# All depthwise-convolution taps of an encoder layer on one engine: POOL's share moved to DVE

## The chip, the cores and the metric

The kernel runs on one core of one Trainium2 chip. The metric is the device time of one execution in microseconds (us), as the median of several runs. The engines are named as the profile names them: PE (TensorE, matrix products), PEld (its weight loads), DVE (VectorE), ACT (ScalarE), POOL (GpSimd) and SP (which issues the DMAs of the loads and stores). Every engine works through its own list of instructions in order, and waits on semaphores for what the others make.

## The reference

One encoder layer, applied to a prompt of 1024 rows and to a sample of 512 rows, of width 1024:

```python
h = rms_norm(x, attn_norm_g)
proj = h @ w_in                      # q 512 | k 128 | v 128 | conv value 512 | conv gate 512
q = apply_rope(rms_norm(q, q_norm_g), cos, sin); k = apply_rope(rms_norm(k, k_norm_g), cos, sin)
attn = blocked_attention(q, k, v)    # 8 heads of 64, 2 k/v heads, no mask
u = cv * jax.nn.sigmoid(cg)
u = depthwise_conv(u, dw_w, width=31, centred) + dw_b
conv = jax.nn.silu(layer_norm(u, ln_g, ln_b))
mixed = jnp.concatenate([rms_norm(attn, attn_out_g), rms_norm(conv, conv_out_g)], axis=-1)
x = x + mixed @ w_out
x = x + expert_choice_ffn(rms_norm(x, ffn_norm_g), ...)   # 16 experts
```

The part that the change touches is the depthwise convolution: 512 channels, and 31 taps for each of them, along the rows.

## The kernel before

**Stages.** The kernel goes through the layer once: the input projection, first for the prompt (group g = 0, 1024 rows), then for the sample (g = 1, 512 rows); the split and the transposes of q and k; attention; the output projection with the router; and the 16 experts, which take most of the time. All of this is one stream per engine, written out by hand. Nothing plans it at run time.

**The projection.** w_in comes in chunks of 256 columns, 7 for each group, in the order `ORDER` (L55): glu 0, tok 0, glu 1, tok 1, glu 2, glu 3, tok 2. A glu chunk holds value and gate of one block of 128 conv channels, c = 0 to 3; a tok chunk holds q or k and v. Each weight is split into a high and a low part, ACT making the high one and DVE the low one (`split_wi`, L891, instruction L896), and PE multiplies them in three passes (L1301 to L1303). PE begins a chunk when its low part is there (`wi_l`). On DVE the order within a chunk is: the low part of the *next* chunk's weights, then the work on this chunk. For a glu chunk that is the product with the sigmoid of the gate (`gated_block`, L906), which writes u of channel block c to `conv[c+1]`; for a tok chunk it is, for each tile of 128 rows, the norms of the heads (`tok_step`, L917 to L928), after which POOL turns the heads (rotary embedding, L483 to L488). DVE may not write the normed heads of a tile before POOL is done with the tile two earlier (`rope_c`).

**The taps.** A tap is one instruction: `conv[c] = conv[c+1] shifted by k, times the tap's weight, plus conv[c]`, in place, 128 channels by 1024 rows for the prompt or by 512 for the sample (L869; the first of the 31, L866, writes the bias too). Each waits for the one before it. DVE's list `TAPS` (L270) holds the 124 prompt taps and then 93 of the sample's (channel blocks 1 to 3). `conv_run(n)` (L855) sets the next n of them into DVE's stream, wherever it is called: 6 after a gated block of the prompt from c = 1 on, 4 after one of the sample, 1 in each `tok_step` between the variance and the root (none in the prompt's last tok chunk), and 1 to 3 in each unit of attention (L1018 to L1022). The 31 sample taps of channel block 0, `POOL_TAPS` (L271), run on POOL after its last rotary instruction, each as two instructions (L499 multiplies into `tapped`, L501 adds), 61 in all with the first one (L496). DVE's first sample tap waits for all of them (`pool_tap`, L865).

**Attention.** 96 units (`UNITS`), one head by one tile of 128 queries: 64 of the prompt, with 1024 keys, then 32 of the sample, with 512. In each unit DVE takes the row maxima of the next unit's scores (L979, `max_unit`), ACT the exponentials (L652), PE transposes the probabilities (L1404), ACT copies them (L671), PE multiplies by v (L1417), and DVE scales the result of the unit before the last one (L987, L990). PE issues the scores (L1392) of unit u+1 before the transposes of unit u. From unit 64 on, the convolution's rows are transposed on PE (`conv_transposes`, L1421) and centred on DVE (`conv_rows`), one tile of 128 rows at each second unit; before the change every such tile waits for all taps of both engines, and for the last prompt unit's exponentials.

By this order DVE does 80 of the 124 prompt taps in the projection (28 of them in the sample's half) and 44 in units 0 to 28; its 93 sample taps take units 29 to 62.

Of the kernel before, what the change touches and what calls it, by code (L numbers as in the profile page):

```python
# [33 lines left out]
P = 128  # L34
# [54 lines left out]
def encoder_layer_kernel(nc, x_prompt, x_sample, w_in, w_out, w_router, w_gate, w_up, w_down,  # L89
# [17 lines left out]
    with ExitStack() as ctx:  # L107
# [3 lines left out]
        def in_region(stack, name, shape, dt):  # L111
            return stack.enter_context(nc.sbuf_tensor(name, shape, dt))
# [18 lines left out]
        with ExitStack() as region:  # L131
# [3 lines left out]
            with ExitStack() as ra:  # L135

                rot_c = in_region(ra, "rot_c", [P, 2, ROT_TILES, HD], F32)
                rot_s = in_region(ra, "rot_s", [P, 2, ROT_TILES, HD], F32)
                qn = in_region(ra, "qn", [P, 2, CCOLS], F32)
                q_turn = in_region(ra, "q_turn", [P, CCOLS], F32)  # L140
                sq = in_region(ra, "sq", [P, CCOLS], F32)
                tapped = in_region(ra, "tapped", [P, N_SAMPLE], F32)
                hstat = in_region(ra, "hstat", [P, 2, 3, 4], F32)
                hT_hi = in_region(ra, "hT_hi", [P, KD, N_PROMPT], F32R)
                hT_lo = in_region(ra, "hT_lo", [P, KD, N_PROMPT], F32R)
                wi_raw = in_region(ra, "wi_raw", [P, 2, KD // 2, CCOLS], F32)
                wi_hi = in_region(ra, "wi_hi", [P, 2, KD, CCOLS], F32R)
                wi_lo = in_region(ra, "wi_lo", [P, 2, KD, CCOLS], F32R)
                xin = in_region(ra, "xin", [P, 2, D], F32)
                sig_a = in_region(ra, "sig_a", [P, 512], F32)  # L150
# [77 lines left out]
        pr_glu = sem("pr_glu"); glu_sig = sem("glu_sig"); glu_u = sem("glu_u")  # L228
        pr_tok = sem("pr_tok"); t_sq = sem("t_sq"); t_ssq = sem("t_ssq"); t_var = sem("t_var"); t_std = sem("t_std")
        t_rstd = sem("t_rstd"); t_norm = sem("t_norm"); rope_a = sem("rope_a"); rope_b = sem("rope_b"); rope_c = sem("rope_c")  # L230
        v_ok = sem("v_ok"); conv_tap = sem("conv_tap"); pool_tap = sem("pool_tap"); pool_mul = sem("pool_mul")
        qk_hi = sem("qk_hi"); qk_lo = sem("qk_lo"); qk_T = sem("qk_T"); q_st_ok = sem("q_st_ok"); k_st_ok = sem("k_st_ok")
        scored = sem("scored"); s_max = sem("s_max"); s_exp = sem("s_exp"); pT = sem("pT"); pT_ok = sem("pT_ok")
        pv = sem("pv"); o_rec = sem("o_rec"); attn_ok = sem("attn_ok")
# [32 lines left out]
        half_no = [sum(HALVES[:n]) for n in range(len(UNITS) + 1)]  # L267


        TAPS = [(0, c, k) for c in range(NC_CONV) for k in range(CONV_K)] + [(1, c, k) for c in (1, 2, 3) for k in range(CONV_K)]  # L270
        POOL_TAPS = [(1, 0, k) for k in range(CONV_K)]  # L271

        def conv_operands(g, c, k):

# [177 lines left out]
        def _(pool):  # L452
# [15 lines left out]
            for n, (g, c, t) in enumerate(TOK_STEPS):  # L468
# [17 lines left out]
                pool.tensor_tensor(src, src, by_head(rot_c), ALU.mult).then_inc(rope_b, 1)  # L486
                pool.wait_ge(rope_b, n + 1)
                pool.tensor_tensor(dst, qn[:, n % 2, 0:w], q_turn[:, 0:w], ALU.add).then_inc(rope_c, 1)  # L488

            for w, (g, c, k) in enumerate(POOL_TAPS):  # L490
                out, u, tap = conv_operands(g, c, k)
                if w:
                    pool.wait_ge(pool_tap, w)
                if k == 0:
                    pool.wait_ge(glu_u, glu_no[g, c, 0] + 1)
                    pool.tensor_scalar(out, u, tap, colp[:, COL_BIAS + c:COL_BIAS + c + 1], ALU.mult, ALU.add  # L496
                                       ).then_inc(pool_tap, 1)
                else:
                    pool.tensor_scalar(tapped[:, :], u, tap, None, ALU.mult).then_inc(pool_mul, 1)  # L499
                    pool.wait_ge(pool_mul, w)  # L500
                    pool.tensor_tensor(out, out, tapped[:, :], ALU.add).then_inc(pool_tap, 1)  # L501

            pool.wait_ge(prompt_rows, 1)
            prompt_h_stored(pool)
# [347 lines left out]
        def _(dve):  # L852
            conv_done = [0]

            def conv_run(n):  # L855

                for w in range(conv_done[0], min(conv_done[0] + n, len(TAPS))):
                    g, c, k = TAPS[w]
                    out, u, tap = conv_operands(g, c, k)
                    if w:  # L860
                        dve.wait_ge(conv_tap, w)
                    if k == 0:
                        dve.wait_ge(glu_u, glu_no[g, c, GROUPS[g][2] // 512 - 1] + 1)
                        if g == 1:
                            dve.wait_ge(pool_tap, len(POOL_TAPS))  # L865
                        dve.tensor_scalar(out, u, tap, colp[:, COL_BIAS + c:COL_BIAS + c + 1], ALU.mult, ALU.add  # L866
                                          ).then_inc(conv_tap, 1)
                    else:
                        dve.scalar_tensor_tensor(out=out, in0=u, scalar=tap, in1=out, op0=ALU.mult, op1=ALU.add  # L869
                                                 ).then_inc(conv_tap, 1)  # L870
                    conv_done[0] = w + 1
# [27 lines left out]
            def gated_block(g, c, b):  # L899
# [6 lines left out]
                dve.tensor_tensor(conv[:, c + 1, base + PAD + b * 512:base + PAD + (b + 1) * 512],  # L906
                                  psum[:, glu_bank(n), :], sig_a[:, :], ALU.mult).then_inc(glu_u, 1)
                if c >= 1 or g == 1:
                    conv_run(6 if g == 0 else 4)

            def tok_step(g, c, t):
                n = tok_no[g, c, t]
# [6 lines left out]
                dve.wait_ge(t_ssq, n + 1)  # L919
                dve.tensor_scalar(hs[:, 0, :], hs[:, 2, :], 1.0 / HD, EPS, ALU.mult, ALU.add).then_inc(t_var, 1)  # L920
                if (g, c) != (0, 2):
                    conv_run(1)
                dve.wait_ge(t_std, n + 1)
                dve.reciprocal(hs[:, 2, :], hs[:, 1, :]).then_inc(t_rstd, 1)
                dve.wait_ge(t_rstd, n + 1)
# [86 lines left out]
            for u in range(NU):  # L1012
# [5 lines left out]
                sample_next = TAPS[min(conv_done[0], len(TAPS) - 1)][0] == 1  # L1018
                if u < PROMPT_UNITS:
                    conv_run(3 - (u % 4 == 0) if sample_next else 2 - u % 2)  # L1020
                else:
                    conv_run(len(TAPS))  # L1022
                if conv_tile_at(u) is not None:
# [274 lines left out]
        def _(pe):  # L1298
# [122 lines left out]
            def conv_transposes(t):  # L1421

                g = 0 if t < ROT_TILES else 1
                col = GROUPS[g][3] + PAD + (t - GROUPS[g][0]) * P
                pe.wait_ge(conv_tap, len(TAPS))
                pe.wait_ge(pool_tap, len(POOL_TAPS))
                pe.wait_ge(s_exp, PROMPT_UNITS)
                if t >= 2:
                    pe.wait_ge(c_cen, t - 1)
# [225 lines left out]
```

## Time and profile before

| | us |
|---|---|
| median of 3 runs | 2700.2 |
| the 3 runs | 2697.67, 2702.76, 2700.2 |
| the profiled execution, its own time | 2701.01 |
| its span, first to last instruction | 2699.0 |
| PE busy, of the span | 2561.4 (95%) |
| DVE busy | 1852.9 (69%) |
| ACT busy | 1394.8 (52%) |
| POOL busy | 392.6 (15%) |
| taps on DVE (L869), 210 instructions | 236.4 |

The mean granted clock of PE is 0.979 of full speed. The page gives shares of the whole span, most of which is the experts. What the taps touch lies in its first quarter, and there the stages have different limits, so the rows below are taken stage by stage. The matmul records are pipelined and their ends are modelled: a PE row of "all busy" says that PE had no gap, not that it worked at its peak. Times in a timeline count from the first instruction of the span.

### The profile page before, as it was taken

The numbers are of one execution on the slowest core, as the hardware profiler recorded it, in microseconds if no ns is written. First come the engines' busy times: TensorE is split into PE (matmuls) and PEld (weight loads), VectorE is DVE, ScalarE is ACT, GpSimd is POOL, SyncE is SP. The second block draws the span as 40 slices with busy tenths as digits, with TensorE's granted clock in tenths as the row PEclk, the third lists the DMA queues.
The fourth block names the chain that finished last, engine by engine and source line by source line (L and its number), as shares of the span: only waits on it lengthen the run. The fifth ranks groups of instructions, "written<-read, shape, count | busy, mean of one in ns | idle before, by whom it ended". The sixth has DMA issues, their size and how long they took to land.

```text
span 2699.0 us, 39954 instructions
## 1 busy us (share of the span) xinstructions
PE 2561.4 (95%) x15886; PEld 2349.4 (87%) x15886; DVE 1852.9 (69%) x2177; ACT 1394.8 (52%) x1686; POOL 392.6 (15%) x326
## 2 busy tenths in 40 slices
PE   6999799997897799999999999999999999999997
PEld 5888689986785789899898998989989899899996
DVE  5787899986348567666676666766667666676673
ACT  4224556667322356555565555655556555565553
POOL 3645790000000101011010110101101001010000
PEclk9999999998997899999999999999999999999998
DMA  5122000002233568677787787777768778777773
GB/s 152 33 63 86 9 1 1 1 1 95 94 117 125 187 226 254 218 259 241 227 254 229 242 249 231 251 221 259 248 224 257 227 240 256 227 248 227 243 245 106
DMA packets 348093, 477.37 MB, mean 177 GB/s; under 512 B 10000, under 2 KB 301200, under 8 KB 347792
## 3 DMA queue, kind: packets, MB, share of 16 engines
q1 hardware_dynamic: 340880, 449.74, 51.5%
q0 software_dynamic: 7040, 25.17, 3.8%
q8 instruction: 127, 2.08, 0.3%
q14 instruction: 46, 0.38, 0.0%
HBM read 449.71 MB, written 25.17 MB: 176 GB/s over the span
## 4 chain that ended last, share of the span: by engine, by line
PE 88%; DVE 5%; ACT 3%; issue 1%; DMA 1%; POOL 1%; SPq 0%; ACTq 0%; POOLq 0%; DVEq 0%
PE psum L1548 30%; PE psum L1550 13%; PE psum L1301 8%; PE psum L1302 8%; PE psum L1303 8%; PE psum L1417 5%; PE psum L1570 4%; PE psum L1571 4%; PE psum L1404 2%; PE psum L1392 2%; DVE conv L869 1%; ACT probs L652 1%; DVE wi_lo L896 1%; DMA xin<-in_x_prompt_dram 0%; PE psum L1533 0%
## 5 line engine op out<-in xcount | busy, mean ns | idle before, releaser
L1208 DVE TENSOR_TENSOR w_lo<-raw,w_hi 128x2048 fp32r<-128x2048 f32 x384 | 880.1, 2292 | 494.8 <-ACT w_hi L761 492.9
L1548 PE MATMUL psum<-xgT,w_hi 128*128 128x384 f32 x4096 | 1168.4, 359 | 2.4 <-issue 2.4
L1550 PE MATMUL psum<-xgT,w_lo 128*128 128x192 f32 x4096 | 1026.4, 251 | 0.0
L761 ACT CAST w_hi<-raw 128x2048 fp32r<-128x2048 f32 x384 | 733.3, 1910 | 332.8 <-PE psum L1571 332.8
L1550 PEld LDWEIGHTS psum<-xgT,w_lo 128*128 128x128 f32 x4096 | 783.7, 191 | 0.6
L1548 PEld LDWEIGHTS psum<-xgT,w_hi 128*128 128x128 f32 x4096 | 770.6, 188 | 3.5 <-issue 2.8
L537 POOL DMA_INDIRECT out_dram<-o_p,put_p x16 | 25.7, 1606 | 1541.8 <-ACT o_s L808 1541.8
L869 DVE SCALAR_TENSOR_TENSOR conv<-conv,colp 128x1024 f32<-128x1024 f32 (+1 forms) x210 | 236.4, 1126 | 4.0
L1301 PE MATMUL psum<-w_hi,hid_st 128*128 128x512 f32 x512 | 212.9, 416 | 0.0
L1570 PE MATMUL psum<-w_hi,hid_st 128*128 128x512 f32 x512 | 202.6, 396 | 0.0
L1571 PE MATMUL psum<-w_lo,hid_st 128*128 128x512 f32 x512 | 202.6, 396 | 0.0
L1302 PE MATMUL psum<-w_lo,hid_st 128*128 128x512 f32 x512 | 202.5, 396 | 0.0
L1303 PE MATMUL psum<-w_hi,hid_st 128*128 128x512 f32 x512 | 202.4, 395 | 0.0
L769 ACT COPY low_g<-psum 128x384 f32<-128x384 f32 x128 | 61.6, 481 | 253.7 <-PE psum L1550 253.7
L1417 PE MATMUL psum<-val,probs_T 128*128 128x128 f32 x1280 | 161.9, 278 | 7.1 <-ACT probs_T L671 5.3
L1417 PEld LDWEIGHTS psum<-val,probs_T 128*128 128x128 f32 x1280 | 151.2, 193 | 12.6 <-ACT probs_T L671 8.5
L772 ACT COPY low_u<-psum 128x384 f32<-128x384 f32 x128 | 61.2, 478 | 190.8 <-PE psum L1550 190.8
L671 ACT COPY probs_T<-psum 128x512 f32<-128x512 f32 x160 | 87.5, 588 | 110.8 <-PE psum L1404 110.8
L1570 PEld LDWEIGHTS psum<-w_hi,hid_st 128*128 128x128 f32 x512 | 96.2, 188 | 23.3
L1571 PEld LDWEIGHTS psum<-w_lo,hid_st 128*128 128x128 f32 x512 | 96.2, 188 | 23.2
L1301 PEld LDWEIGHTS psum<-w_hi,hid_st 128*128 128x128 f32 x512 | 96.3, 188 | 23.0
L1303 PEld LDWEIGHTS psum<-w_hi,hid_st 128*128 128x128 f32 x512 | 96.2, 188 | 23.0
(192 smaller groups left out, 3509.9 us busy)
## 6 DMA issues: line engine op xcount, KB each, us to landing
raw<-in_w_gate_dram SPq DMA_DIRECT2D x128, 1024.0 KB, 5.3
raw<-in_w_up_dram SPq DMA_DIRECT2D x128, 1024.0 KB
raw<-in_w_down_dram SPq DMA_DIRECT2D x128, 1024.0 KB, 4.9
wi_raw<-in_w_in_dram SPq DMA_DIRECT2D x56, 256.0 KB, 3.7
out_dram<-x SPq DMA_DIRECT2D x12, 512.0 KB, 2.6
h_rows<-h SPq DMA_DIRECT2D x12, 512.0 KB, 2.9
xin<-in_x_prompt_dram SPq DMA_DIRECT2D x8, 512.0 KB, 3.4
wo_raw<-in_w_out_dram SPq DMA_DIRECT2D x8, 512.0 KB, 5.8
```

Of the source, the lines that this page charges most:

```text
L671: act.copy(probs_T[:, u % 2, hf * 512:(hf + 1) * 512], psum[:, 4 + m % 3, :]).then_inc(pT_ok, 1)
L761: act.copy(w_hi[:, j % SPLIT_SLOTS, :], raw[:, j % RAW_SLOTS, :]).then_inc(e_hi, 1)
L869: dve.scalar_tensor_tensor(out=out, in0=u, scalar=tap, in1=out, op0=ALU.mult, op1=ALU.add).then_inc(conv_tap, 1)
L1208: dve.tensor_tensor(w_lo[:, j % SPLIT_SLOTS, :], raw[:, j % RAW_SLOTS, :], w_hi[:, j % SPLIT_SLOTS, :].bitcast(F32), ALU.subtract).then_in ...
L1301: pe.matmul(out, a_hi, b_hi, start=start, stop=False)
L1302: pe.matmul(out, a_hi, b_lo, start=False, stop=False)
L1303: return pe.matmul(out, a_lo, b_hi, start=False, stop=stop)
L1417: last = pe.matmul(psum[:, 7, 0:NKV * HD], probs_T[:, u % 2, i * P:(i + 1) * P], val[:, GROUPS[g][0] + i, :], start=(i == 0), stop=(i == n ...
L1548: pe.matmul(bank[:, 0:2 * CAP], w_hi[:, slot, w0:w0 + P], xgT[:, half, k, :], start=(k == 0), stop=False, skip_group_check=True)
L1550: last = pe.matmul(bank[:, 0:CAP], w_lo[:, slot, w0:w0 + P], xgT[:, half, k, 0:CAP], start=False, stop=(k == KD - 1), skip_group_check=True)
L1570: pe.matmul(psum[:, 6 + half, :], both, hi, start=first, stop=False)
L1571: last = pe.matmul(psum[:, 6 + half, :], both, lo, start=False, stop=end)
```

## The change

`POOL_TAPS` and everything that belongs to it goes: POOL's loop of 61 instructions, the buffer `tapped`, the semaphores `pool_tap` and `pool_mul`, and DVE's and PE's waits on them. `TAPS` takes in the sample's channel block 0, so that DVE has 248 taps, of which the last 124 are the sample's. In the sample's half of the projection DVE does 6 taps after each of the four gated blocks where it did 4, and 2 in each `tok_step` of the first two tok chunks where it did 1: 8 + 8 = 16 more there, all of the prompt's, 1024 rows wide. The transposes of the prompt's conv tiles wait for the first 124 taps alone, and from unit 64 to 77 `conv_run` is called with 1 in place of "all that are left". Counted through by the code, the projection then ends with 96 prompt taps done; units 0 to 18 take the other 28 (and one of the sample's), units 19 to 63 the rest of the sample's 124, the last two in unit 63.

```diff
--- before.py
+++ after.py
@@ -139,7 +139,6 @@
                 qn = in_region(ra, "qn", [P, 2, CCOLS], F32)
                 q_turn = in_region(ra, "q_turn", [P, CCOLS], F32)
                 sq = in_region(ra, "sq", [P, CCOLS], F32)
-                tapped = in_region(ra, "tapped", [P, N_SAMPLE], F32)
                 hstat = in_region(ra, "hstat", [P, 2, 3, 4], F32)
                 hT_hi = in_region(ra, "hT_hi", [P, KD, N_PROMPT], F32R)
                 hT_lo = in_region(ra, "hT_lo", [P, KD, N_PROMPT], F32R)
@@ -228,7 +227,7 @@
         pr_glu = sem("pr_glu"); glu_sig = sem("glu_sig"); glu_u = sem("glu_u")
         pr_tok = sem("pr_tok"); t_sq = sem("t_sq"); t_ssq = sem("t_ssq"); t_var = sem("t_var"); t_std = sem("t_std")
         t_rstd = sem("t_rstd"); t_norm = sem("t_norm"); rope_a = sem("rope_a"); rope_b = sem("rope_b"); rope_c = sem("rope_c")
-        v_ok = sem("v_ok"); conv_tap = sem("conv_tap"); pool_tap = sem("pool_tap"); pool_mul = sem("pool_mul")
+        v_ok = sem("v_ok"); conv_tap = sem("conv_tap");
         qk_hi = sem("qk_hi"); qk_lo = sem("qk_lo"); qk_T = sem("qk_T"); q_st_ok = sem("q_st_ok"); k_st_ok = sem("k_st_ok")
         scored = sem("scored"); s_max = sem("s_max"); s_exp = sem("s_exp"); pT = sem("pT"); pT_ok = sem("pT_ok")
         pv = sem("pv"); o_rec = sem("o_rec"); attn_ok = sem("attn_ok")
@@ -267,8 +266,9 @@
         half_no = [sum(HALVES[:n]) for n in range(len(UNITS) + 1)]
 
 
-        TAPS = [(0, c, k) for c in range(NC_CONV) for k in range(CONV_K)] + [(1, c, k) for c in (1, 2, 3) for k in range(CONV_K)]
-        POOL_TAPS = [(1, 0, k) for k in range(CONV_K)]
+        TAPS = [(0, c, k) for c in range(NC_CONV) for k in range(CONV_K)] + [(1, c, k) for c in range(NC_CONV) for k in range(CONV_K)]
+
+        PROMPT_TAPS = NC_CONV * CONV_K
 
         def conv_operands(g, c, k):
 
@@ -487,19 +487,6 @@
                 pool.wait_ge(rope_b, n + 1)
                 pool.tensor_tensor(dst, qn[:, n % 2, 0:w], q_turn[:, 0:w], ALU.add).then_inc(rope_c, 1)
 
-            for w, (g, c, k) in enumerate(POOL_TAPS):
-                out, u, tap = conv_operands(g, c, k)
-                if w:
-                    pool.wait_ge(pool_tap, w)
-                if k == 0:
-                    pool.wait_ge(glu_u, glu_no[g, c, 0] + 1)
-                    pool.tensor_scalar(out, u, tap, colp[:, COL_BIAS + c:COL_BIAS + c + 1], ALU.mult, ALU.add
-                                       ).then_inc(pool_tap, 1)
-                else:
-                    pool.tensor_scalar(tapped[:, :], u, tap, None, ALU.mult).then_inc(pool_mul, 1)
-                    pool.wait_ge(pool_mul, w)
-                    pool.tensor_tensor(out, out, tapped[:, :], ALU.add).then_inc(pool_tap, 1)
-
             pool.wait_ge(prompt_rows, 1)
             prompt_h_stored(pool)
             pool.sem_inc(dma_turn, 1)
@@ -861,8 +848,6 @@
                         dve.wait_ge(conv_tap, w)
                     if k == 0:
                         dve.wait_ge(glu_u, glu_no[g, c, GROUPS[g][2] // 512 - 1] + 1)
-                        if g == 1:
-                            dve.wait_ge(pool_tap, len(POOL_TAPS))
                         dve.tensor_scalar(out, u, tap, colp[:, COL_BIAS + c:COL_BIAS + c + 1], ALU.mult, ALU.add
                                           ).then_inc(conv_tap, 1)
                     else:
@@ -906,7 +891,7 @@
                 dve.tensor_tensor(conv[:, c + 1, base + PAD + b * 512:base + PAD + (b + 1) * 512],
                                   psum[:, glu_bank(n), :], sig_a[:, :], ALU.mult).then_inc(glu_u, 1)
                 if c >= 1 or g == 1:
-                    conv_run(6 if g == 0 else 4)
+                    conv_run(6)
 
             def tok_step(g, c, t):
                 n = tok_no[g, c, t]
@@ -919,7 +904,7 @@
                 dve.wait_ge(t_ssq, n + 1)
                 dve.tensor_scalar(hs[:, 0, :], hs[:, 2, :], 1.0 / HD, EPS, ALU.mult, ALU.add).then_inc(t_var, 1)
                 if (g, c) != (0, 2):
-                    conv_run(1)
+                    conv_run(1 if g == 0 or c == 2 else 2)
                 dve.wait_ge(t_std, n + 1)
                 dve.reciprocal(hs[:, 2, :], hs[:, 1, :]).then_inc(t_rstd, 1)
                 dve.wait_ge(t_rstd, n + 1)
@@ -1018,6 +1003,8 @@
                 sample_next = TAPS[min(conv_done[0], len(TAPS) - 1)][0] == 1
                 if u < PROMPT_UNITS:
                     conv_run(3 - (u % 4 == 0) if sample_next else 2 - u % 2)
+                elif u < PROMPT_UNITS + 2 * ROT_TILES - 2:
+                    conv_run(1)
                 else:
                     conv_run(len(TAPS))
                 if conv_tile_at(u) is not None:
@@ -1422,8 +1409,7 @@
 
                 g = 0 if t < ROT_TILES else 1
                 col = GROUPS[g][3] + PAD + (t - GROUPS[g][0]) * P
-                pe.wait_ge(conv_tap, len(TAPS))
-                pe.wait_ge(pool_tap, len(POOL_TAPS))
+                pe.wait_ge(conv_tap, PROMPT_TAPS if g == 0 else len(TAPS))
                 pe.wait_ge(s_exp, PROMPT_UNITS)
                 if t >= 2:
                     pe.wait_ge(c_cen, t - 1)
```

## Rows read from the trace of the kernel before

**Rows 1.** Stage table: stretch, length, busy PE, PEld, DVE, ACT, POOL; PE clock; DMA.

```profile
223.70:295.00 71.30, 67.11 (x427) 60.51 (x425) 65.56 (x91) 26.01 (x50) 41.44 (x41) 1.00 0.21 60
295.00:329.00 34.00, 21.89 (x149) 18.97 (x150) 23.64 (x38) 21.52 (x34) 31.90 (x27) 0.90 0.00 1
329.00:411.40 82.40, 73.47 (x550) 66.39 (x549) 77.48 (x89) 45.83 (x83) 78.58 (x43) 1.00 0.00 1
411.40:567.00 155.60, 155.60 (x1205) 144.88 (x1204) 148.54 (x237) 95.96 (x172) 0.34 (x1) 1.00 0.01 1
```

**Rows 2.** Groups by line, DVE, sample's half: count, busy, mean ns, idle before.

```profile
L869 DVE SCALAR_TENSOR_TENSOR conv<-conv,colp 128x1024 f32<-128x1024 f32 x25 | 35.3, 1411 | 0.4
L896 DVE TENSOR_TENSOR wi_lo<-wi_raw,wi_hi 128x1024 fp32r<-128x1024 f32 x10 | 13.6, 1404 | 0.0
L928 DVE TENSOR_TENSOR qn<-psum,hstat 128x256 f32<-128x256 f32 x8 | 3.4, 424 | 1.4 <-POOL tok L488 1.2
...
L906 DVE TENSOR_TENSOR conv<-psum,sig_a 128x512 f32<-128x512 f32 x3 | 2.1, 693 | 3.0 <-ACT sig_a L589 3.0
```

**Rows 3.** Waits, 222 to 300 us: in total, times, longest.

```profile
PE psum L1301 <- DVE wi_lo L896: 0.4, 1, 0.4
```

**Rows 4.** Timeline, DVE, sample's half: start, us, instruction, idle before it.

```profile
239.84 1.77 DVE L869 SCALAR_TENSOR_TENSOR conv<-conv,colp 128x1024 f32<-128x1024 f32 x1
...
280.39 0.69 DVE L906 TENSOR_TENSOR conv<-psum,sig_a 128x512 f32<-128x512 f32 x1 [2.01 <-ACT sig_a L589]
281.00 5.24 DVE L869 SCALAR_TENSOR_TENSOR conv<-conv,colp 128x1024 f32<-128x1024 f32 x4
...
294.99 0.73 DVE L963 TENSOR_TENSOR q_split<-tok,q_split 128x512 fp32r<-128x512 f32 x1
```

**Rows 5.** Timeline, PE, the first transposes of q.

```profile
296.36 1.94 PE L1376 MATMUL psum<-ident,q_split 128*128 128x128 f32 x8 [5.12 <-DVE k_split L965]
```

**Rows 6.** Stage table, PE after that gap, columns as in the first group.

```profile
298.00:300.00 2.00, 2.00 (x11) 2.00 (x10) 0.69 (x1) 0.81 (x1) 1.84 (x4) 0.50 0.02 4
```

**Rows 7.** Timeline, ACT, split and transposes of q and k.

```profile
299.19 1.01 ACT L644 CAST q_st<-psum 128x1024 fp32r<-128x1024 f32 x1 [4.13 <-PE psum L1379]
...
302.66 0.62 ACT L636 CAST q_split<-tok 128x512 fp32r<-128x512 f32 x1
303.18 0.41 ACT L637 CAST k_split<-k_tok 128x256 fp32r<-128x256 f32 x1
303.72 1.01 ACT L644 CAST q_st<-psum 128x1024 fp32r<-128x1024 f32 x1
...
326.71 1.01 ACT L644 CAST q_st<-psum 128x1024 fp32r<-128x1024 f32 x1 [1.77 <-PE psum L1379]
```

**Rows 8.** Timeline, DVE, attention beside POOL's taps.

```profile
338.28 1.23 DVE L979 TENSOR_REDUCE smx<-psum 128x1 f32<-128x1024 f32 x1 [0.42 <-PE psum L1392]
...
396.22 3.50 DVE L869 SCALAR_TENSOR_TENSOR conv<-conv,colp 128x1024 f32<-128x1024 f32 x2
```

**Rows 9.** Timeline, DVE, attention after POOL's last tap.

```profile
411.41 1.23 DVE L979 TENSOR_REDUCE smx<-psum 128x1 f32<-128x1024 f32 x1 [0.42 <-PE psum L1392]
412.55 2.60 DVE L869 SCALAR_TENSOR_TENSOR conv<-conv,colp 128x1024 f32<-128x1024 f32 x2
...
418.68 1.23 DVE L979 TENSOR_REDUCE smx<-psum 128x1 f32<-128x1024 f32 x1 [0.42 <-PE psum L1392]
```

**Rows 10.** Timeline, DVE, the last sample taps and the first sample unit.

```profile
550.62 2.32 DVE L869 SCALAR_TENSOR_TENSOR conv<-conv,colp 128x512 f32<-128x512 f32 x3
...
566.98 0.68 DVE L979 TENSOR_REDUCE smx<-psum 128x1 f32<-128x512 f32 x1
...
569.69 0.28 DVE L990 TENSOR_SCALAR tok<-psum,smx 128x64 f32<-128x64 f32 x1 [1.96 <-PE psum L1417]
```

**Rows 11.** Groups by line, POOL, 299 to 412 us.

```profile
L499 POOL TENSOR_SCALAR tapped<-conv,colp 128x512 f32<-128x512 f32 x30 | 57.1, 1903 | 3.0
...
L496 POOL TENSOR_SCALAR conv<-conv,colp 128x512 f32<-128x512 f32 x1 | 0.8, 768 | 0.0
```

## The prediction

> **What bounds the kernel now.** I read the stage table first, because the page's shares are a mean over stages with different limits. In the sample's half of the projection, 223.7 to 295.0, DVE is busy for 65.6 of 71.3 us and PE for 67.1 [rows 1]: both are full, and the reader should see that neither has room. Then the groups of DVE's lines, for what little idle time it has: 3.0 us before the gated products, waiting for ACT's sigmoid (and so for PE), and 1.2 us waiting for POOL's rotation [rows 2]. The waits say the same from PE's side: there it waits for DVE's low parts of the weights just once, for 0.4 us [rows 3]. PE and DVE are in balance here to less than a microsecond.
>
> The split of q and k, 295 to 329, is bound by nobody's busy time (ACT 21.5, DVE 23.6 of 34 us [rows 1]): a chain from ACT's split to DVE's, to PE's transposes and back. In attention up to 411.4 DVE is the fullest, 77.5 of 82.4 us, and POOL runs taps for 78.6 of them. From there to 567.0 PE has no gap at all, and DVE is busy for 148.5 of 155.6 [rows 1].
>
> So the taps of POOL aren't free: DVE's own run longer beside them. Two taps of 1024 rows take 3.50 us while POOL taps [rows 8] and 2.60 when it has stopped [rows 9].
>
> **The change, part by part.** There is one cost and there are two gains, and all three lie on the path, since every later stage hangs on the one before and nothing later is timed by a clock of its own.
>
> *1. Sixteen more taps in the sample's half (cost).* Four taps in a row with POOL idle take 5.24 us, 1.31 each [rows 4]; 16 x 1.31 = 21.0 us of DVE work. What can hide them is DVE's idle time alone, as its stream is in order: behind each tap stand the low part of the weights of the next chunk, on which PE's next chunk waits, and the norms that end the stage. The 3.0 us of waiting for the sigmoid go, since PE, held back by late weights by then, is still done with a chunk before DVE comes to it. The 1.2 us for the rotation go too, because each tile takes DVE one tap longer and POOL no longer. PE, on the other hand, now gets gaps of 7 to 9 us between chunks (eight added taps less what is hidden, in front of tok 1 and of glu 3). After its gap of 5.12 us in the present run [rows 5] the granted clock was 0.50, the 1.2 GHz level [rows 6]. One chunk at that level for some microseconds is hidden behind DVE's taps, except where DVE would come to glu 3 early (it now waits there for 2.01 us [rows 4]): I put 0.7 us back. Sum: 21.0 - 3.0 - 1.2 + 0.7 = +17.5 us at the end of the projection.
>
> Bounds. Below, the clock costs nothing and DVE also loses some of its collisions with the rotation: the 25 taps there average 1.41 us against the free 1.31, so 2.5 us, which gives 21.0 - 4.2 - 2.5 = 14.3. Above, each of the eight taps added to tok chunks meets a rotary instruction and takes the 1.77 us of the tap at 239.84 [rows 4], 0.46 more: 17.5 + 3.7 = 21.2. I take 17.5: POOL's rotary instructions are the same in number, and it is their number, not the taps', that limits the collisions.
>
> Here a rule of the Trainium skill speaks against the change. On this row a tap beside the rotation took 1.77 us and a free one 1.31 [rows 4]. The page "SBUF — State Buffer", section "Who interferes with whom", says that a DVE instruction with two SBUF inputs and a GpSimd instruction that reads SBUF exclude one another, and that the one issued second waits for the whole of the other. By that rule each of the eight taps would wait for a whole POOL instruction, 0.77 us for a short one [rows 11], 6.2 us in all, and the sum would be +13.8 us in place of the +7.6 below. The row shows a wait of about half an instruction; the rule as a rival follows below.
>
> *2. POOL silent from the end of the rotation on: split of q and k (gain).* ACT's q copies start at 299.19 and 326.71, 27.5 us for 11 tiles, while the first pair of tiles took 4.53 us (299.19 to 303.72) [rows 7]. In the pairs that take longer it is DVE's split that is stretched beside POOL's taps. At 4.53 for each pair, 5.5 x 4.53 = 24.9: a gain of 2.6 us. Bounds: nothing, if the chain is limited otherwise, and 27.5 - 11 x (1.01 + 0.62 + 0.41) = 5.1, where ACT's own three copies per tile are the limit [rows 7].
>
> *3. POOL silent: attention (gain).* From the reduction at 338.28 [rows 8] to the one at 411.41 [rows 9] there are 18 units, 73.13 us, 8.13 for a pair. The pair after it, with the same taps and POOL idle, takes 418.68 - 411.41 = 7.27 [rows 9]; 9 x 7.27 = 65.4, a gain of 7.7. It can't be much more: DVE's reductions then wait for PE's scores in each pair (0.42 us at 411.41 and 418.68 [rows 9]), and PE has no gap [rows 1], so PE is what is late next. The two units before 338.28 give nothing, as that reduction waits for the scores as well [rows 8]. Bounds: nothing (the last but one rival), and 82.4 - 73.5 = 8.9, if all of PE's gaps in that stretch go [rows 1].
>
> *4. Other units.* Ten units change from prompt taps (1.5 each) to sample taps (2.75 each). Prompt units cost 7.27 / 2 = 3.64 us, and the 43 from 411.41 to 566.98, mostly sample ones, 155.57 / 43 = 3.62 [rows 9, 10]: no difference. At the end, units 62 and 63 do three taps more, 0.77 us each [rows 10]. The two in unit 63 come after the first sample unit's reduction, where DVE now waits 1.96 us for PE [rows 10]: hidden; the third costs at most 0.8. I put 0.4 for all three; without that cover it would be 2.3.
>
> *5. The waits.* All taps end in unit 63, and the transposes of the prompt's conv tiles wait, before and after, for unit 63's exponentials. Waiting for prompt taps alone changes nothing, and the calls with 1 from unit 64 on find no taps left. POOL's next work, after its taps, comes long after the projection (the gathers of the experts); nothing moves there. DVE's and PE's dropped waits on POOL had been met: POOL's last tap ends at 411.4 [rows 1], DVE's first sample tap comes some 34 us later.
>
> Sum: 17.5 - 2.6 - 7.7 + 0.4 = +7.6 us. The profiled execution took 2701.0 us, 2.0 more than its span; 2701.0 + 7.6 = 2708.6. The median of three is 0.8 lower: 2707.8.
>
> **The rivals.**
> - *The projection hides more (not slower).* If the collisions fall to nothing and PE's clock costs nothing, part 1 is 14.3; if the split of q and k then comes down to ACT's limit (-5.1) and attention gives its 8.9, the sum is 14.3 - 5.1 - 8.9 + 0.4 = 0.7: 2700.9. The point from which it decides is a shift of the projection's end of about 12 to 14 us. For it: DVE's stream holds stretched instructions (the low parts, 1.40 us on average [rows 2]), and ACT alone could pass a tile in 2.04. Against it: the rotation stays on POOL, and PE's scores already hold attention. It is the same time within what can be measured; to be faster, the taps would have to be hidden outright, which DVE's 65.6 of 71.3 us leaves no room for.
> - *The collisions grow.* The added taps stand where POOL rotates. At the bound of part 1, +3.7: +11.3, 2711.5; by the whole-instruction price, 2714.0. For it: taps of 1.77 [rows 4]. Against it: most of the taps there, at a mean of 1.41, are hardly touched.
> - *No gain in attention.* If PE's pace and not the taps made the pairs 8.13 us long, part 3 is nothing and the time 2715.5. Against it: PE is busy for 73.5 of 82.4 us there and for all of 155.6 afterwards [rows 1].
> - *The change doesn't do what it says.* For the waits of the conv tiles that is my forecast (part 5), at no price.
>
> **How the numbers follow.** A measurement of this kernel can tell about 0.2%, 5.4 us, from no change: slower is above 2705.6. The forecast of 2707.8, itself 2704 to 2711, gets 0.62; the projection that hides more 0.20, with times of 2697 to 2704; the growing collisions 0.15, 2711 to 2714; no gain in attention 0.03. The range, 2701 to 2713, leaves out about 0.2. Of the forecast about 0.12 falls below 2705.6, so slower gets 0.50 + 0.18 = 0.68, the same 0.12 + 0.16 = 0.28, and faster, as the far end of the first rival, 0.04.
>
> **What would show each step.** In the profile after: q's first split on DVE (294.99 now [rows 4]) at about 312.5; PE with gaps of 7 to 9 us before tok 1 and glu 3, waiting for the low parts; no idle time of DVE before its gated products; 31.4 us in place of 34.0 from there to the first reduction; pairs of 7.3 us from the first prompt units on; the first reduction of 512 at about 574.5, where it is now at 566.98 [rows 10]; and every stage from there on as long as before. The prediction is wrong if the end of the projection moves by less than 13 us, if taps in the tok chunks average over 1.7 us, or if the pairs stay at 8 us with POOL idle.

## The result

The changed kernel takes 2711.1 us (median of 6 runs, 2710.1 to 2711.7); the kernel before, run beside it, 2701.8. The ratio is 1.0034, with a 95% interval of 1.0024 to 1.0044: slower by 9.3 us. The profiled execution has a span of 2708.3 us, 9.3 more than before.

The stage table of the changed kernel, with the columns of [rows 1] and cut at the same instructions: sample's half of the projection, split of q and k, the prompt's attention.

```profile
225.00:316.60 91.60, 71.89 (x427) 64.53 (x425) 86.78 (x106) 25.85 (x50) 40.23 (x41) 0.90 0.16 47
316.60:347.40 30.80, 20.93 (x149) 18.17 (x150) 20.37 (x37) 21.21 (x34) 3.82 (x8) 0.92 0.00 1
347.40:578.00 230.60, 228.05 (x1759) 211.70 (x1757) 217.76 (x338) 141.45 (x256) 0.00 (x0) 1.00 0.00 1
```

The sample's half is 91.6 us long where it was 71.3. DVE is busy for 86.8 of that, where it was for 65.6 of 71.3, and PE for 71.9, where it was for 67.1 [rows 1]: the balance of the two is gone, and DVE sets the pace, but for one wait of 2.68 us that is told below. The mean granted clock there is 0.90 and was 1.00. The other two stages are shorter, 30.8 in place of 34.0 and 230.6 in place of 238.0.

Between the starts of the same instructions (the sample's first gated product, q's first split on DVE, the first row maximum, the first and the last one of 512 keys, the last instruction) the two profiled executions compare as follows, in us:

| stage | before | after | difference |
|---|---|---|---|
| up to the sample's first gated product | 223.68 | 225.01 | +1.33 |
| sample's half of the projection | 71.31 | 91.62 | +20.31 |
| split of q and k | 34.00 | 30.82 | -3.18 |
| prompt's attention | 237.99 | 230.56 | -7.43 |
| sample's attention | 73.81 | 71.95 | -1.86 |
| from there on | 2058.2 | 2058.3 | +0.1 |

The first row is scatter: the two kernels issue the same instructions there, and over the executions below it lies between 223.6 and 225.3 where that code is unchanged. Most of the fifth is scatter too: 0.5 us of it comes in the first nine units and stands also in an experiment with the same taps, the rest in the last three units, whose time varies between executions (71.95 to 73.81 in all that have no taps there).

DVE in the sample's half, to be held beside [rows 4]:

```profile
239.89 3.30 DVE L854 SCALAR_TENSOR_TENSOR conv<-conv,colp 128x1024 f32<-128x1024 f32 x2
...
254.65 0.68 DVE L891 TENSOR_TENSOR conv<-psum,sig_a 128x512 f32<-128x512 f32 x1
...
286.27 8.70 DVE L854 SCALAR_TENSOR_TENSOR conv<-conv,colp 128x1024 f32<-128x1024 f32 x6
...
299.93 0.69 DVE L891 TENSOR_TENSOR conv<-psum,sig_a 128x512 f32<-128x512 f32 x1 [2.68 <-ACT sig_a L576]
300.53 7.89 DVE L854 SCALAR_TENSOR_TENSOR conv<-conv,colp 128x1024 f32<-128x1024 f32 x6
...
316.63 0.73 DVE L948 TENSOR_TENSOR q_split<-tok,q_split 128x512 fp32r<-128x512 f32 x1
```

Six taps with POOL idle take 7.89 us, 1.31 each, as before. Two of them beside the rotation (239.89) take 3.30 and not 2.60. The gated products of glu 1 and glu 2 (254.65 is the first) wait for nothing now; that of glu 3 (299.93) waits 2.68 us, where the prediction had expected 0.7. PE shows why. Its gap ahead of tok 1 first, then glu 3, then the clock; the last two lines are glu 3 in the kernel before, its first product and the one after its last:

```profile
254.78 0.58 PE L1288 MATMUL psum<-wi_hi,hT_hi 128*128 128x256 f32 x1 [7.78 <-DVE wi_lo L881]
```

```profile
285.80 0.80 PE L1288 MATMUL psum<-hT_hi,wi_hi 128*128 128x512 f32 x1 [6.09 <-DVE wi_lo L881]
286.39 0.63 PE L1289 MATMUL psum<-hT_lo,wi_hi 128*128 128x512 f32 x1
286.82 0.63 PE L1290 MATMUL psum<-hT_hi,wi_lo 128*128 128x512 f32 x1
...
298.64 0.39 PE L1289 MATMUL psum<-hT_lo,wi_hi 128*128 128x512 f32 x1
298.87 0.39 PE L1290 MATMUL psum<-hT_hi,wi_lo 128*128 128x512 f32 x1
```

```profile
288.00:290.00 2.00, 2.00 (x6) 1.54 (x6) 1.93 (x3) 1.04 (x1) 0.60 (x1) 0.50 0.66 190
```

```profile
268.53 0.50 PE L1301 MATMUL psum<-hT_hi,wi_hi 128*128 128x512 f32 x1 [0.38 <-DVE wi_lo L896]
...
279.56 0.28 PE L1301 MATMUL psum<-wi_hi,hT_hi 128*128 128x256 f32 x1
```

It has gaps of 7.78 us ahead of tok 1 and 6.09 ahead of glu 3, both ended by DVE's low parts (`wi_lo`). After the second the granted clock is 0.50, the 1.2 GHz level: products begin 0.43 us apart (286.39, 286.82), and 0.23 apart at the chunk's end, when it is back at 2.4 GHz. The chunk, from 285.80 to the next one's first product at 299.10, takes 13.3 us; the same chunk took 11.0 in the kernel before (268.53 to 279.56), with the clock at 1.00.

DVE in attention, beside [rows 8, 9]:

```profile
364.01 1.23 DVE L964 TENSOR_REDUCE smx<-psum 128x1 f32<-128x1024 f32 x1 [0.42 <-PE psum L1379]
365.15 2.60 DVE L854 SCALAR_TENSOR_TENSOR conv<-conv,colp 128x1024 f32<-128x1024 f32 x2
...
371.28 1.23 DVE L964 TENSOR_REDUCE smx<-psum 128x1 f32<-128x1024 f32 x1 [0.42 <-PE psum L1379]
```

The pairs of prompt units take 7.27 us from the third unit on, the time that only those after POOL's last tap took before, and still wait 0.42 us for PE's scores.

### The profile page after: what moved, and what is told of

Its sections match the earlier page's. It is cut to its first block, busy times and chain, and to the rows that moved or that the text cites. A ratio compares the mean times of both kernels' runs of the same rounds, so it can differ in the third digit from the quotient of the medians.

```text
span 2708.3 us, 39915 instructions
## 1 busy us (share of the span) xinstructions
PE 2563.4 (95%) x15886; PEld 2351.2 (87%) x15886; DVE 1864.0 (69%) x2208; ACT 1393.4 (51%) x1686; POOL 282.5 (10%) x265
## 4 chain that ended last, share of the span: by engine, by line
PE 87%; DVE 6%; ACT 3%; issue 2%; DMA 1%; POOL 0%; SPq 0%; ACTq 0%; POOLq 0%; DVEq 0%
PE psum L1534 30%; PE psum L1536 13%; PE psum L1288 8%; PE psum L1289 8%; PE psum L1290 8%; PE psum L1404 5%; PE psum L1556 4%; PE psum L1557 4%; PE psum L1391 3%; PE psum L1379 2%; DVE conv L854 2%; DVE wi_lo L881 1%; ACT probs L639 1%; DMA xin<-in_x_prompt_dram 0%; PE psum L1519 0%
## 5 line engine op out<-in xcount | busy, mean ns | idle before, releaser
L854 DVE SCALAR_TENSOR_TENSOR conv<-conv,colp 128x1024 f32<-128x1024 f32 (+1 forms) x240 | 252.4, 1052 | 5.0
```

## The experiments

All stage times are between the starts of the same instructions as above. "Half" is the sample's half of the projection.

| kernel | median us | half | split | prompt's attention | sample's attention |
|---|---|---|---|---|---|
| before | 2701.7 to 2702.3 | 71.31 | 34.00 | 237.99 | 73.81 |
| after | 2711.1 | 91.62 | 30.82 | 230.56 | 71.95 |
| e1, no extra taps | 2707.3 | 71.30 | 31.63 | 230.75 | 88.10 |
| e2, extra taps alone | 2728.7 | 91.22 | 33.39 | 245.62 | 72.45 |
| e3, POOL's taps left out | 2691.4 | 71.34 | 31.64 | 230.19 | 73.80 |
| e4, two taps later | 2709.8 | 89.09 | 31.76 | 230.54 | 73.29 |
| e5, taps spread | 2693.5 | 71.39 | 30.73 | 230.41 | 73.35 |
| e6, PE's gap filled | 2709.9 | 89.38 | 31.47 | 230.46 | 73.29 |
| e7, POOL only writes | 2691.8 | 71.32 | 31.61 | 230.16 | 73.78 |
| e8, POOL reads one input | 2696.3 | 71.33 | 31.66 | 234.03 | 73.78 |

### e1: the changed kernel without its 16 extra taps

```diff
-                    conv_run(6)
+                    conv_run(6 if g == 0 else 4)
...
-                    conv_run(1 if g == 0 or c == 2 else 2)
+                    conv_run(1)
```

> The changed kernel without its 16 extra taps in the sample's half of the projection: 4 after a gated block and 1 per tok step there, as before; POOL still does none. 27 sample taps are then left over for units 64 to 78. My theory: the projection's extension is those 16 taps alone, so q's first split is back at 295 (within 2 us, the start of the program varies by that), split of q and k takes 30.8 us, the first reduction of 512 comes 230.6 us after the first reduction; the 27 taps cost 27 x 0.77 = 20.8 us in the sample units, of which the waits of DVE there (about 0.5 per unit) hide 7: net -10.6 + 14 = +3, 2705. Rival, the sample units hide the taps: 2691. Rival, the projection stays long because POOL's share of waits was what kept it short: over 2715.

Measured: 2707.3 us, ratio to before 1.0020 [1.0011, 1.0030]. The half is back at 71.30 to the hundredth of what it was, so its 20.3 us are the 16 taps and nothing else of the change. The 27 taps left over cost 14.3 us in the sample units by the table, where about 14 were expected, and 15.7 if the last three units, which vary by themselves, are left out. POOL's share of the taps has to go somewhere, and at the end too there is little room. Most of it is the heap in unit 78, ahead of the conv rows:

```profile
595.53 0.74 DVE L854 SCALAR_TENSOR_TENSOR conv<-conv,colp 128x512 f32<-128x512 f32 x1
...
597.40 10.21 DVE L854 SCALAR_TENSOR_TENSOR conv<-conv,colp 128x512 f32<-128x512 f32 x13
```

Thirteen taps of 0.78 us in a row, 10.2 us in which the stage stands; most of the rest are the fourteen that go singly into units 64 to 77 (0.74 at 595.53), about 0.3 each. The prompt's conv rows run here while sample taps are still open, so in this kernel the new wait of their transposes does something; in the changed kernel all taps end in unit 63.

### e2: the kernel before with the 16 extra taps

```diff
-                    conv_run(6 if g == 0 else 4)
+                    conv_run(6)
...
-                    conv_run(1)
+                    conv_run(1 if g == 0 or c == 2 else 2)
```

> The kernel before with the 16 extra taps in the sample's half of the projection alone: POOL keeps its 31. My theory: the sample's half grows by 20.3 us as in the changed kernel, then split of q and k takes 34 us and the pairs of prompt units 8.1 us as before, because POOL taps; DVE's first sample tap, now in unit 19, comes at about 429 and has to wait for POOL's last one at about 433. 2701.8 + 20.3 + 2 = 2724. Rival, the pairs in the changed kernel are shorter because 28 and not 44 prompt taps are left for attention: pairs of 7.3 and 2714.

Measured: 2728.7 us, ratio 1.0098 [1.0081, 1.0115]. The half is 91.2 us as in the changed kernel. The rival is out: with 28 prompt taps left for attention and POOL at work, the pairs still take 8.16 us. I was 4.7 us low, most of it by the price of the new wait, which I had put at 2:

```profile
357.78 1.23 DVE L979 TENSOR_REDUCE smx<-psum 128x1 f32<-128x1024 f32 x1 [0.57 <-PE psum L1392]
...
365.94 1.22 DVE L979 TENSOR_REDUCE smx<-psum 128x1 f32<-128x1024 f32 x1 [0.42 <-PE psum L1392]
```

```profile
432.75 0.55 DVE L866 TENSOR_SCALAR conv<-conv,colp 128x512 f32<-128x512 f32 x1 [7.28 <-POOL conv L501]
```

DVE's first sample tap waits 7.28 us for POOL's last one, and attention takes 245.6 us. So moving taps ahead without freeing POOL is worse than either.

### e3: the kernel before without POOL's taps

```diff
-            for w, (g, c, k) in enumerate(POOL_TAPS):
-                ...
-                        if g == 1:
-                            dve.wait_ge(pool_tap, len(POOL_TAPS))
...
-                pe.wait_ge(pool_tap, len(POOL_TAPS))
```

> The kernel before without POOL's 31 taps and the waits on them: the convolution of the sample's channel block 0 is left out, nothing else changes. My theory: POOL's silence alone gives both gains, 3.2 us in the split of q and k (30.8 in place of 34.0) and 7.4 us in attention (pairs of 7.27 in place of 8.13): 2701.8 - 10.6 = 2691.2. Rival, the gains came from fewer prompt taps in attention: 2701.8. Rival, only the split or only attention gains: 2694.4 or 2698.6.

Measured: 2691.4 us, ratio 0.9962 [0.9949, 0.9974]: 10.9 us less. The split and the prompt's attention are those of the changed kernel to within a microsecond, with 44 prompt taps in attention as before. The two gains come from POOL's silence and not from fewer taps of DVE's.

### e4: two taps moved ahead of glu 3

```diff
-                    conv_run(6)
+                    conv_run(6 if g == 0 or c < 2 else 8 if c == 2 else 4)
```

> The changed kernel with two taps moved from behind glu 3 to before it: 8 after glu 2's gated block, 4 after glu 3's. In the changed kernel DVE waits 2.68 us for glu 3's sigmoid, 2.01 in the kernel before; my theory is that this wait is PE's chunk, which starts late for its weights and runs some microseconds at the 1.2 GHz level after the gap, and that DVE comes to it 2.6 us early. With two more taps before it, the wait is gone and the projection ends 2.6 us earlier: 2708.5 against the changed kernel's 2711.1. Rival, glu 3's weights come later as well, by way of the low parts behind the two taps, or the wait appears at another place: 2711.

Measured: 2709.8 us; ratio to before 1.0029 [1.0017, 1.0040], the changed kernel's being 1.0034. In the profile the half is 2.5 us shorter:

```profile
286.54 11.34 DVE L854 SCALAR_TENSOR_TENSOR conv<-conv,colp 128x1024 f32<-128x1024 f32 x8
297.80 2.35 DVE L881 TENSOR_TENSOR wi_lo<-wi_raw,wi_hi 128x1024 fp32r<-128x1024 f32 x2
300.07 0.68 DVE L891 TENSOR_TENSOR conv<-psum,sig_a 128x512 f32<-128x512 f32 x1
```

Eight taps and the low parts last until 300.1, and the gated product behind them waits for nothing. The total moved by half of that, 1.3 us, which is within the scatter of the runs; the stage is what shows it. That DVE came too early to glu 3 is shown; that the clock made glu 3 late is e6's question.

### e6: PE kept at work through its gap

```diff
                     ch = CHUNKS * g + place
+                    if (g, kind, c) == (1, "glu", 3):
+                        n = glu_no[g, c, 0]
+                        pe.wait_ge(glu_u, n - 1)
+                        for _ in range(26):
+                            pe.matmul(psum[:, glu_bank(n), :], hT_hi[:, 0, 0:P], hT_hi[:, 0, 0:512], start=True, stop=True)
```

> The changed kernel, with PE made to work through its gap ahead of glu 3 of the sample: 26 products (about 5.9 us) into the bank that glu 3's first product overwrites. In the changed kernel PE starts glu 3 at 285.8 after a gap of 6.1 us, runs at the 1.2 GHz level until about 290.5 and takes 13.3 us for a chunk of 10.9, and DVE then waits 2.68 us for it. My theory: with no gap the clock stays at 2.4 GHz, the chunk takes 10.9 us, DVE's wait falls below 0.5 us, and the sample's half takes 89.2 us in place of 91.6. Rival, the chunk is long for its operands or the weights that are loaded meanwhile: the wait stays at 2.7 and the half at 91.6.

Measured: the half takes 89.38 us in place of 91.62, the total 2709.9. PE's timeline, the clock and DVE's wait:

```profile
278.42 6.05 PE L1348 MATMUL psum<-hT_hi 128*128 128x512 f32 x26
285.02 0.50 PE L1288 MATMUL psum<-hT_hi,wi_hi 128*128 128x512 f32 x1 [0.55 <-DVE wi_lo L881]
```

```profile
286.00:288.00 2.00, 2.00 (x10) 1.64 (x10) 1.97 (x2) 0.49 (x1) 1.76 (x2) 1.00 0.87 236
```

```profile
296.86 0.69 DVE L891 TENSOR_TENSOR conv<-psum,sig_a 128x512 f32<-128x512 f32 x1 [0.38 <-ACT sig_a L576]
```

With 26 products in the gap the granted clock stays at 1.00, the 2.4 GHz level, where it was 0.50 in the same place, and DVE's wait falls from 2.68 to 0.38 us, by the 2.3 us that the chunk had lost. The weights are loaded meanwhile as before, at 236 GB/s from 286 to 288, so the slow chunk is the clock after the gap and not the loading. The total, 1.3 us lower, is within the scatter of the runs.

### e7 and e8: what it is in POOL's taps that holds up DVE's

In both the convolution of the sample's channel block 0 is left out, and POOL runs something else in the place of its taps.

```diff
+            for i in range(150):                                            # e7
+                ...
+                pool.memset(tapped[:, :], 0.0).then_inc(pool_mul, 1)
...
+            for i in range(60):                                             # e8
+                out, u, tap = conv_operands(1, 0, i % CONV_K)
+                ...
+                pool.tensor_scalar(tapped[:, :], u, tap, None, ALU.mult).then_inc(pool_mul, 1)
```

> The kernel before with POOL's 61 tap instructions replaced by 150 memsets of a buffer of 512 columns, which read nothing (the convolution of the sample's channel block 0 is left out). Two theories of why DVE's taps take longer beside POOL's. By the shared read port, only a POOL instruction that reads holds up a DVE instruction with two inputs in SBUF: two taps take 2.60 us beside memsets, pairs 7.3 us, and the total is that of no POOL work, 2691. If any POOL instruction holds them up: about 3.5 us for two taps, pairs of 8.1, and up to 2700.

> The kernel before with POOL's 61 tap instructions replaced by 60 that only multiply (one input in SBUF, one output), without the additions (the convolution of the sample's channel block 0 is left out). If one POOL input is enough to hold up DVE's taps: two taps take about 3.5 us beside them, as in the kernel before. If it takes POOL's two-input additions: 2.6 us, and pairs of 7.3.

POOL's group, then two of DVE's taps in attention beside it, first of e7 and then of e8:

```profile
L493 POOL MEMSET tapped<- 128x512 f32 x150 | 79.3, 529 | 8.6
```

```profile
345.80 2.60 DVE L861 SCALAR_TENSOR_TENSOR conv<-conv,colp 128x1024 f32<-128x1024 f32 x2
```

```profile
L496 POOL TENSOR_SCALAR tapped<-conv,colp 128x512 f32<-128x512 f32 x60 | 111.1, 1852 | 5.5
```

```profile
352.44 3.00 DVE L864 SCALAR_TENSOR_TENSOR conv<-conv,colp 128x1024 f32<-128x1024 f32 x2
```

Beside 150 memsets, which keep POOL busy for 79 us, DVE's two taps take the free 2.60 us, and the total (2691.8) is that of no POOL work at all. Beside POOL's multiplications with one input they take 3.00, and beside the mixture with additions of two inputs, in the kernel before, 3.50 [rows 8]. So a POOL instruction that reads holds up a DVE tap (two inputs, both in SBUF) and a memset doesn't. That the number of POOL's inputs makes the size is the nearest reading of 0, 0.40 and 0.90 us; the instructions differ in kind and length as well, and no run takes that apart. My expectation for e8 missed: I had put it at 3.5 or 2.6, and it lies between, with attention at 234.0, half-way too. The split of q and k gains as much in e8 (31.66) as without any POOL work (31.64): there the multiplications alone cost nothing that can be measured.

Single instructions show who waits, and for how long: a tap behind a multiplication and a multiplication behind a tap in e8, then a tap behind an addition in the kernel before.

```profile
376.13 1.56 POOL L496 TENSOR_SCALAR tapped<-conv,colp 128x512 f32<-128x512 f32 x1
376.27 1.62 DVE L864 SCALAR_TENSOR_TENSOR conv<-conv,colp 128x1024 f32<-128x1024 f32 x1
```

```profile
371.67 1.28 DVE L864 SCALAR_TENSOR_TENSOR conv<-conv,colp 128x1024 f32<-128x1024 f32 x1
371.78 2.60 POOL L496 TENSOR_SCALAR tapped<-conv,colp 128x512 f32<-128x512 f32 x1
```

```profile
380.81 1.51 POOL L501 TENSOR_TENSOR conv<-conv,tapped 128x512 f32<-128x512 f32 x1
381.20 2.19 DVE L869 SCALAR_TENSOR_TENSOR conv<-conv,colp 128x1024 f32<-128x1024 f32 x1
```

A tap that begins 0.14 us behind a multiplication takes 1.62 us, 0.34 more than the 1.28 of a free one, and a tap 0.39 behind an addition 2.19, 0.91 more. The multiplication that begins 0.11 us behind a tap takes 2.60, 1.04 more than the 1.56 that recurs otherwise. (POOL's spans are rough in the profile.)

### e5: the added taps in places where DVE idles

The changed kernel with the taps of its POOL share put elsewhere: 5 more in each of the prompt's first two tok chunks, 4 ahead of the sample's first gated product, three left for the sample units.

```diff
+                if (g, c) == (1, 0):
+                    conv_run(4)
                 dve.wait_ge(glu_sig, n + 1)
...
-                    conv_run(6)
+                    conv_run(6 if g == 0 else 4)
...
-                    conv_run(1 if g == 0 or c == 2 else 2)
+                    conv_run(2 if g == 0 and t >= 3 else 1)
```

> The changed kernel with the same work on POOL (no taps), but the added taps put where DVE idles in the projection's first half: 5 more in each of the prompt's first two tok chunks (tiles 3 to 7, where DVE waits 1.4 us per tile for the rotation) and 4 ahead of the sample's first gated block (where it waits 6.1 us for PE); in the sample's half 4 and 1 as before the change. My theory: the price of a tap is that of its place; here the projection ends as before, within 2 us, split and attention keep their gains (30.8 to 31.6 and 230.5), three taps are left for the sample units: 2702 - 10.5 = 2691.5, range 2690 to 2695. Rival, a tap costs 1.3 us wherever DVE has work behind it: 14 x 1.3 = 18 us, 2710. Rival, taps beside the rotation hold up POOL's rotation, which is what sets the pace of the prompt's tok chunks: 10 x 0.9 = 9 us, 2700.

Measured: 2693.5 us, ratio to before 0.9972 [0.9961, 0.9984]: faster than both kernels, by 8.2 and 17.6 us. The half is as before, split and attention keep the gains. The first gated product of the sample comes at 228.67, 5.0 us later than before, but the prompt's second gated product, ahead of all added taps, came 2.2 later in this execution; 2.8 us are left for 14 taps, 0.2 each. DVE in the prompt's first tok chunk, first before, then with the added taps, and ahead of the sample's first gated product:

```profile
84.82 0.42 DVE L928 TENSOR_TENSOR qn<-psum,hstat 128x256 f32<-128x256 f32 x1 [1.43 <-POOL tok L488]
```

```profile
81.22 0.42 DVE L915 TENSOR_TENSOR qn<-psum,hstat 128x256 f32<-128x256 f32 x1
...
82.09 3.45 DVE L854 SCALAR_TENSOR_TENSOR conv<-conv,colp 128x1024 f32<-128x1024 f32 x2
...
85.66 0.42 DVE L915 TENSOR_TENSOR qn<-psum,hstat 128x256 f32<-128x256 f32 x1
```

```profile
222.38 0.81 DVE L851 TENSOR_SCALAR conv<-conv,colp 128x1024 f32<-128x1024 f32 x1
223.22 3.93 DVE L854 SCALAR_TENSOR_TENSOR conv<-conv,colp 128x1024 f32<-128x1024 f32 x3
228.67 0.69 DVE L893 TENSOR_TENSOR conv<-psum,sig_a 128x512 f32<-128x512 f32 x1 [1.52 <-ACT sig_a L576]
```

The four ahead of the gated product (222.38 and 223.22) lie in a wait for PE that was 6.11 us long before and is now 1.52. Two in a tok step beside the rotation take 3.45 us, but a step there took 3.8 us before, 1.43 of it a wait for the rotation. The wait is gone and the step takes 4.4 (81.22 to 85.66): a tap costs 0.7 there and not 1.3. The ten of them had put the prompt's next gated products back by 4.1 us, and the waits behind, that of the sample's first product among them, took part of it up again.

## Why the prediction was right, point by point

The forecast was +7.6 us, and +9.3 came; the direction and the mechanism of every part held, and two terms of part 1 were mis-sized. That the total came nearer than part 1 is in part luck: part 1 was 2.8 us too low, parts 2 to 4 together 0.7 better than forecast, and 0.4 of scatter before and behind them went the same way.

**Part 1, +17.5 forecast, +20.3 measured.** The stage grew by the taps, as e1 and e2 show from both sides (71.30 without them, 91.22 with them alone). Without its waits DVE's stream grew by 21.9 us (20.3, plus 4.6 of waits before: 3.0, 1.2 and a last one of 0.34; less 3.0 after: 2.68 and the same 0.34); by the stage tables its busy time grew by 21.2. The forecast had 21.0. The other 0.9 are collisions with the rotation, which the sum had left as they were; that is well under the 3.7 of the bound and the 6.2 by the whole-instruction price. They are a balance, as DVE's groups in the half show, the taps before and then taps and low parts after:

```profile
L869 DVE SCALAR_TENSOR_TENSOR conv<-conv,colp 128x1024 f32<-128x1024 f32 x27 | 37.8, 1401 | 0.4
```

```profile
L854 DVE SCALAR_TENSOR_TENSOR conv<-conv,colp 128x1024 f32<-128x1024 f32 x42 | 59.3, 1413 | 1.0
L881 DVE TENSOR_TENSOR wi_lo<-wi_raw,wi_hi 128x1024 fp32r<-128x1024 f32 x10 | 12.4, 1280 | 0.0
```

With the first taps of a block, which have a line of their own (0.9 us before, 2.0 after), the taps took 22.6 us more, about 2.1 more than sixteen free ones, fifteen at 1.31 and one first tap at 0.89. The low parts, fewer of them beside the rotation, took 12.4 in place of 13.6 [rows 2]. The prediction's reason, that the number of rotary instructions limits the collisions and not that of the taps, came near in the sum only: the added taps met more of them, and the low parts fewer.

The waits for the sigmoid of glu 1 and glu 2 and for the rotation went, as said. The term that was furthest off is the last one: "I put 0.7 us back" for PE's clock after its gaps. The wait before glu 3 did not fall to 0.7; it grew to 2.68, of which e6 puts 2.3 down to the clock. The mechanism was named, its size was not worked out. The trace of the kernel before held it: after the gap of 5.12 us, from which PE came at 296.36 [rows 5], the granted clock was 0.50 from 298 to 300 [rows 6], and still in the next stretch:

```profile
300.00:302.00 2.00, 1.71 (x9) 1.31 (x7) 0.94 (x2) 1.28 (x4) 1.82 (x3) 0.50 0.00 0
```

At half speed for some 5 us a chunk loses over 2 us, by an estimate from these rows. e6 takes most of the wait away (0.38 is left) and e4 hides it.

Of the signs that were named, the end of the projection moved by 20.3 us beyond its later start, the taps in the first two tok chunks of the half took 1.5 us on average, and the pairs 7.27. Two signs didn't come: PE's gap before glu 3 was 6.09 us and not 7 to 9, and DVE did idle before glu 3's product.

**Part 2, -2.6 forecast, -3.2 measured**; -2.2 to -3.3 over the seven executions in which POOL does no reading after its rotation. The loop of two tiles takes 4.52 us from the start:

```profile
320.82 1.01 ACT L631 CAST q_st<-psum 128x1024 fp32r<-128x1024 f32 x1 [4.13 <-PE psum L1366]
...
325.34 1.01 ACT L631 CAST q_st<-psum 128x1024 fp32r<-128x1024 f32 x1 [0.95 <-PE psum L1366]
...
329.86 1.01 ACT L631 CAST q_st<-psum 128x1024 fp32r<-128x1024 f32 x1 [0.94 <-PE psum L1366]
...
345.15 1.01 ACT L631 CAST q_st<-psum 128x1024 fp32r<-128x1024 f32 x1 [0.73 <-PE psum L1366]
```

The forecast took 4.53 from the one free pair of [rows 7], which held, and counted 5.5 pairs; from the first q copy to the last there are five and one short step of 1.74 us (343.41 to 345.15), 24.3 us and not 24.9.

**Parts 3 and 4, -7.7 and +0.4 forecast, -7.4 measured** together. The first two units gave nothing (9.3 us before and after), and the pairs came at 7.27. e3, which has POOL's silence without the taps more at the end, gains 7.8, so that these cost about 0.4, as far as a few tenths can be told between executions. e3 and e2 show that it's POOL's silence and not the smaller number of prompt taps.

**Part 5, no effect of the waits**, held: the transposes of the conv tiles begin at the same place in the units. Only where sample taps are left for the sample units, as in e1 and e5, does the wait for prompt taps alone do something.

**The rivals.** That the projection hides more fell: it would have needed idle time that the half did not have, and e5 shows that such time lies one stage earlier. That the collisions grow was right in sign, with 0.9 in place of 3.7. On the rule of the Trainium skill ("SBUF — State Buffer", section "Who interferes with whom"): its condition, a DVE instruction with two SBUF inputs against a POOL one that reads and not against one that only writes, is what e7 and e8 show (2.60 us beside writes, 3.00 and 3.50 beside reads). Its price for the one that comes second, the whole of the other instruction, is not: the tap at 376.27 would then have begun its 1.28 us at 377.69 and ended at 378.97, and it ended at 377.89. A tap pays 0.34 us behind a multiplication of 1.56 and 0.91 behind an addition of 1.51. POOL pays nearly the whole: 1.04 us behind a tap of 1.28. The 0.77 us of [rows 11] is one first tap, and not the length of the instructions that taps meet.

## What to carry to other kernels

An off-path engine isn't free if it reads the memory that the bounding engine reads: price its work by what the other's instructions lose beside it. Moving work to the bounding engine costs its full duration where two engines are in balance, and next to nothing where that engine waits; here such taps cost 1.27 us each in the sample's half of the projection and 0.2 on average in the places of e5, which is the difference between 9.3 us slower and 8.2 faster. When a change opens gaps of 6 to 8 us on PE, the slow clock after them has a price too: 2.3 us ahead of glu 3, for which DVE waited, and nothing ahead of tok 1, where DVE had work left.

## What the runs showed of the hardware

- POOL memsets (529 ns on average, 150 of them) leave DVE's taps of two SBUF inputs at their free time; POOL multiplications reading one input add 0.4 us to two taps, and the mixture with two-input additions 0.9.
- The slowing goes both ways, and not evenly: a tap of 1.28 us loses 0.34 behind a multiplication of 1.56 us, and a multiplication behind a tap loses 1.04 (e8).
- PE's granted clock after a gap of 6.09 us: 0.50 for the first 4.9 us of the next chunk (products 0.43 us apart from 286.39 to 290.66), at a cost of 2.3 us on a chunk of 11.0; with the gap filled by 26 products of no use it stayed at 1.00.
